# Sigmoids of a recurrent mixer written as hyperbolic tangents, and one transposition moved by one item

**Profiler page.** How to read it: one execution, slowest core, us unless ns; L and a number is a source line. 1 busy time by engine, 2 the same in 40 slices (tenths; PEclk the granted TensorE clock), 3 DMA queues, 4 the chain that set the end, 5 groups by cost and what they waited for, 6 DMA issues and landing times.

```text
span 3322.1 us, 46336 instructions
## 1 busy us (share of the span) xinstructions
PE 3163.7 (95%) x18494; PEld 2406.5 (72%) x18494; DVE 1974.0 (59%) x3362; ACT 1424.6 (43%) x2611; POOL 0.2 (0%) x4
## 2 busy tenths in 40 slices
PE   8988999999999998999999999899999999999878
PEld 7446666688888877778888666677745887787766
DVE  3635667657666666775554633577644576656575
ACT  2213555654333344553233532466521554444333
POOL 0000000000000000000000000000000000000000
PEclk9999999999999999999999855799999999999999
DMA  7510000042233255633333300000034334455545
GB/s 268 190 45 1 1 1 1 32 133 83 86 109 111 92 191 204 205 110 114 105 108 114 124 12 5 21 22 28 3 130 152 128 105 144 142 193 199 181 155 184
DMA packets 254519, 351.33 MB, mean 106 GB/s; under 512 B 12384, under 2 KB 142048, under 8 KB 251104
## 3 DMA queue, kind: packets, MB, share of 16 engines
q1 hardware_dynamic: 254304, 348.37, 31.3%
HBM read 263.91 MB, written 84.41 MB: 105 GB/s over the span
## 4 chain that ended last, share of the span: by engine, by line
PE 74%; DVE 11%; DMA 9%; issue 4%; ACT 2%; SPq 0%; DVEq 0%; ACTq 0%
PE ps L199 71%; DMA wr<-in_w_down 6%; DVE wl L407 3%; DMA hid<-ob 2%; PE ps L1573 1%; DVE NM L2430 1%; PE ps L935 1%; ACT wh L383 1%; DVE MM L3191 1%; DVE ob L1326 0%; DVE Yf L508 0%; PE ps L2875 0%; DMA wr<-hid 0%; DVE QT L2449 0%; DVE RT L2448 0%
## 5 line engine op out<-in xcount | busy, mean ns | idle before, releaser
L199 PE MATMUL ps<-ffn_h,wh 128*128 128x512 f32 x2176 | 672.8, 390 | 11.2 <-DVE ob L1326 8.0
L407 DVE TENSOR_TENSOR wl<-wr,wh 128x512 fp32r<-128x512 f32 x610 | 403.0, 687 | 279.4 <-ACT wh L383 276.8
L383 ACT ACTIVATE wh<-wr 128x512 fp32r<-128x512 f32 x610 | 364.1, 625 | 468.7 <-PE ps L199 270.0
L199 PEld LDWEIGHTS ps<-ffn_h,wh 128*128 128x128 f32 x2176 | 408.1, 188 | 100.4 <-DVE ob L1326 12.2
L199 PE MATMUL ps<-ffn_h,wl 128*128 128x512 f32 x1088 | 423.9, 390 | 0.0
L199 PE MATMUL ps<-in_h,wh 128*128 128x512 f32 x1200 | 370.9, 390 | 4.5 <-DVE Yf L837 4.5
L199 PE MATMUL ps<-wh,wh 128*128 128x512 f32 x756 | 302.7, 400 | 46.5 <-DVE wl L407 46.5
L199 PE MATMUL ps<-wl,wh 128*128 128x512 f32 x756 | 299.8, 397 | 0.0
L199 PE MATMUL ps<-wh,wl 128*128 128x512 f32 x756 | 299.7, 396 | 0.0
L199 PEld LDWEIGHTS ps<-in_h,wh 128*128 128x128 f32 x1200 | 225.7, 188 | 52.1 <-DVE Yf L837 4.9
L199 PEld LDWEIGHTS ps<-ffn_h,wl 128*128 128x128 f32 x1088 | 204.5, 188 | 42.9
(11 more groups left out here) (371 smaller groups left out, 5228.9 us busy)
## 6 DMA issues: line engine op xcount, KB each, us to landing
hid<-ob SPq DMA_DIRECT2D x174, 256.0 KB, 2.3
wr<-hid SPq DMA_DIRECT2D x84, 512.0 KB, 4.5
wr<-in_w_down SPq DMA_DIRECT2D x72, 512.0 KB, 3.7
wr<-in_w_up SPq DMA_DIRECT2D x54, 512.0 KB, 4.6
wr<-in_w_in SPq DMA_DIRECT2D x42, 512.0 KB, 5.1
kept<-ob SPq DMA_DIRECT2D x84, 256.0 KB, 2.0
late<-in_w_ada SPq DMA_DIRECT2D x16, 1024.0 KB, 7.4
wr<-in_w_out SPq DMA_DIRECT2D x32, 512.0 KB, 4.3
```

The lines of the kernel that those rows point to most:

```text
L199: return e.op.matmul(out, left, right, start=start, stop=stop, skip_group_check=True)
L383: e.op.activation(self.rows(s)[0], src, ACT.Copy).then_inc(*e.event(self.name + "_act", ("w_high", self.name, s)))
L407: e.op.tensor_tensor(lo, src, hi.bitcast(F32), ALU.subtract).then_inc(*e.event(self.name + "_dve", ("w_low", self.name, s), *done))
```

**Timings so far.**

| what | value |
|---|---|
| time, median of 3 runs (lowest to highest) | 3341.72 us (3333.16 to 3345.52) |
| the profiled execution's own time | 3323.86 us |
| its span in the trace | 3322.1 us |
| busy in the span: PE, DVE, ACT | 95%, 59%, 43% |
| chain of work that ended last: PE, DVE, DMA, issue, ACT | 74%, 11%, 9%, 4%, 2% |
| granted TensorE clock, mean of the span | 0.954 |
| ACT's table loads at the first sigmoid of a unit (L2900) | 8, 1283 ns each |
| tanh at L2815, between two exponentials of the attention | no table load before or behind it |

**Reference program.**

```python
p = p + (prev - p) * shift_mu
r, k, v, cw, ca, cg = jnp.split(p, splits, axis=-1)
w_log = -jax.nn.softplus(-(w0 + jnp.tanh(cw) @ w2)) - 0.5
decay = jnp.exp(-jnp.exp(w_log))          # = exp(-exp(-0.5) * sigmoid(w0 + tanh(cw) @ w2))
a = jax.nn.sigmoid(a0 + ca @ a2)
g = jax.nn.sigmoid(cg) @ g2
kk = k * k_k / |k * k_k|
k = k * (1.0 + (a - 1.0) * k_a)
# recurrence with rows r, decay, k, v, -kk, kk * a
...
gate_a = jax.nn.sigmoid(p_gate[..., :D_MODEL])
gate_b = jax.nn.sigmoid(p_gate[..., D_MODEL:])
```

**Change tried.** The sigmoids of the decay, the rate, the gate's hidden rows and the last two blocks of the gates become tanh of half the argument on ACT, by sigmoid(x) = 0.5 tanh(x/2) + 0.5. Halved biases are made once, in a small tile HV. The "times 0.5 plus 0.5" is done on DVE: as an instruction of its own for the decay (128x512 in each unit), for the gate's hidden rows (128x1024, once) and for the two gate blocks (once); for the rate it is folded into instructions that were there (`rate_k`, `b` and `bt`). Two further sigmoids of the projection (`from_bank`, `finish`) stay as they are. For the first unit alone (j == 0), the transposition `b_rows` and its copy, with all that follows in their lists, move by one step, on PE and on ACT.

```diff
     def last_scalar(self, e):
-        for what in ("p7", "p4"):
-            super().late_scalar(e, what, self.pairs - 1)
+        for b in self.last_blocks():
+            e.wait_ge(("summed", self.name, b), "gate_half")
+            m = b[0] - 26
+            e.op.activation(self.out(b), self.out(b), ACT.Tanh, scale=0.5, bias=self.after.HV[:, 12 + m:13 + m]).then_inc(
+                *e.event(self.name + "_act", ("last_tanh", b)))
+    def last_vector(self, e):
+        for b in self.last_blocks():
+            e.wait_ge(("last_tanh", b))
+            e.op.tensor_scalar(self.out(b), self.out(b), 0.5, 0.5, ALU.mult, ALU.add).then_inc(*e.event(self.name + "_dve", ("final", self.name, b)))
...
     def begin_scalar(self, e):
-        e.op.activation(self.SG[:, :], self.SG[:, :], ACT.Sigmoid).then_inc(*e.event("mix_act", "gate_hidden"))
+        e.op.activation(self.SG[:, :], self.SG[:, :], ACT.Tanh, scale=0.5).then_inc(*e.event("mix_act", "gate_tanh"))
...
     def begin_vector(self, e):
         self.shifted(e, 1, 13, self.SG, 0, 1024, ("gate_hidden",), True)
-        yield
+        for i, name in enumerate(("w0", "a0", "k_a")):
+            x = e.op.tensor_scalar(self.HV[:, 4 * i:4 * i + 4], self.k.vec(name, 0, 4), 0.5, None, ALU.mult)
+        x.then_inc(*e.event("mix_dve", "halves"))
+        e.op.tensor_scalar(self.HV[:, 12:28], self.k.vec("gate_b", 0, 16), 0.5, None, ALU.mult).then_inc(*e.event("mix_dve", "gate_half"))
+        yield
+        self.into.last_vector(e)
+        e.wait_ge("gate_tanh")
+        e.op.tensor_scalar(self.SG[:, :], self.SG[:, :], 0.5, 0.5, ALU.mult, ALU.add).then_inc(*e.event("mix_dve", "gate_hidden"))
         yield from self.enter_vector(e, 0)
...
     def enter_tensor(self, e, j):
         self.rows_tensor(e, j, "a_rows", ...)
         yield
+        if j == 0:
+            yield
         self.rows_tensor(e, j, "b_rows", ...)
...
     def enter_scalar(self, e, j):
-        e.op.activation(ld[:, :], k.out(("decay", j)), ACT.Sigmoid, bias=k.vec("w0", hp)).then_inc(*e.event("mix_act", ("read", ("decay", j))))
+        e.op.activation(ld[:, :], k.out(("decay", j)), ACT.Tanh, scale=0.5, bias=self.HV[:, hp:hp + 1]).then_inc(*e.event("mix_act", ("read", ("decay", j))))
...
-        e.op.activation(a_[:, :], k.out(("rate", j)), ACT.Sigmoid, bias=k.vec("a0", hp)).then_inc(*e.event("mix_act", ("read", ("rate", j))))
+        e.op.activation(a_[:, :], k.out(("rate", j)), ACT.Tanh, scale=0.5, bias=self.HV[:, 4 + hp:5 + hp]).then_inc(*e.event("mix_act", ("read", ("rate", j))))
...
         self.rows_copy(e, j, "a_rows", self.AV)
         yield
+        if j == 0:
+            yield
         self.rows_copy(e, j, "b_rows", self.Btm)
...
     def enter_vector(self, e, j):
+        e.wait_ge(("read", ("decay", j)))
+        e.op.tensor_scalar(ld[:, :], ld[:, :], 0.5, 0.5, ALU.mult, ALU.add).then_inc(*done("rate"))
         e.wait_ge(("read", ("rate", j)))
-        e.op.tensor_scalar(E2[:, :], a_[:, :], -1.0, k.vec("k_a", hp), ALU.add, ALU.mult).then_inc(*done("rate_k"))
+        e.op.tensor_scalar(E2[:, :], a_[:, :], -1.0, self.HV[:, 8 + hp:9 + hp], ALU.add, ALU.mult).then_inc(*done("rate_k"))
...
-        e.op.tensor_tensor(a_[:, :], a_[:, :], kk[:, :], ALU.mult).then_inc(*done("b"))
+        e.op.scalar_tensor_tensor(a_[:, :], a_[:, :], 1.0, kk[:, :], ALU.add, ALU.mult).then_inc(*done("b"))
...
-        e.op.tensor_tensor(self.Bt[:, sl], a_[:, :], E2[:, :], ALU.mult).then_inc(*done("bt"))
+        e.op.scalar_tensor_tensor(self.Bt[:, sl], a_[:, :], 0.5, E2[:, :], ALU.mult, ALU.mult).then_inc(*done("bt"))
```

More of the change, by code:

```diff
@@ L2622, in last_scalar, with last_blocks @@
     def last_scalar(self, e):
-        for what in ("p7", "p4"):
-            super().late_scalar(e, what, self.pairs - 1)
+        for b in self.last_blocks():
[3 more added lines that the diff above has]
+                *e.event(self.name + "_act", ("last_tanh", b)))
+    def last_blocks(self):
+        return [b for what in ("p7", "p4") for b in self.blocks(what, self.pairs - 1, 0) if what != "p2" and self.finishes(b[0])]
+    def last_vector(self, e):
+        for b in self.last_blocks():
+            e.wait_ge(("last_tanh", b))
+            e.op.tensor_scalar(self.out(b), self.out(b), 0.5, 0.5, ALU.mult, ALU.add).then_inc(*e.event(self.name + "_dve", ("final", self.name, b)))
     def last_store(self, e):
@@ L2728, in __init__ @@
         self.GC = k.sb("GC", [128, 16], 118.5)
+        self.HV = k.sb("HV", [128, 28], 118.75)
         self.WA = k.sb("WA", [128, 512], 204)
@@ L2898, in enter_scalar @@
         yield
-        e.wait_ge(("mm", ("decay", j)), ("sum_log", j - 1) if j else None)
-        e.op.activation(ld[:, :], k.out(("decay", j)), ACT.Sigmoid, bias=k.vec("w0", hp)).then_inc(*e.event("mix_act", ("read", ("decay", j))))
+        e.wait_ge(("mm", ("decay", j)), ("sum_log", j - 1) if j else "halves")
+        e.op.activation(ld[:, :], k.out(("decay", j)), ACT.Tanh, scale=0.5, bias=self.HV[:, hp:hp + 1]).then_inc(*e.event("mix_act", ("read", ("decay", j))))
         e.wait_ge(("mm", ("rate", j)), ("mm", ("b_rows", j - 1)) if j else None)
-        e.op.activation(a_[:, :], k.out(("rate", j)), ACT.Sigmoid, bias=k.vec("a0", hp)).then_inc(*e.event("mix_act", ("read", ("rate", j))))
+        e.op.activation(a_[:, :], k.out(("rate", j)), ACT.Tanh, scale=0.5, bias=self.HV[:, 4 + hp:5 + hp]).then_inc(*e.event("mix_act", ("read", ("rate", j))))
         yield
@@ L2968, in enter_vector @@
         e.op.scalar_tensor_tensor(k_[:, :], E2[:, :], 1.0, k_[:, :], ALU.add, ALU.mult).then_inc(*done("key"))
-        e.wait_ge("scan", ("read", ("decay", j)))
+        e.wait_ge("scan", ("rate", j))
         e.op.tensor_tensor_scan(L[:, :], self.SCM[:, :], ld[:, :], 0.0, ALU.mult, ALU.add).then_inc(*done("sum_log"))
```

**Predicted.** PE was taken to bound the attention, at half clock from about 1918 us. From 3341.7 us, about 70 us (66 for five heads, some 2 for transpositions, 1 to 3 for tanh) left about 3272; predicted 3273 us, range 3257 to 3340.

**Outcome.** Change in run time: -3.0%.

The changed kernel takes 3238.07 us (median of 4 runs, 3233.25 to 3238.88) beside 3337.44 us of the kernel before; the ratio is 0.9703, 95% interval 0.9667 to 0.9739. A second comparison on another chip gave 0.971 (0.967 to 0.975). The profiled executions differ by 85.0 us (spans 3322.1 and 3237.1 us).

What follows compares the result with a forecast made beforehand.

Steps and rivals of the forecast that it cites:

- the wait would go and the clock stay up: Second block's attention, first unit: with b_rows one item later, PE's 1.87 us wait goes and the clock is expected to stay up.
- Its reason for the clock: Attention before the wait: attention alone, with a head's boundary in it, was said to have run at full clock there.
- the main term: Attention behind the wait: about five heads at full instead of half clock, 5 x 13.2 = 66 us gained.
- The full-clock head: Attention before the wait: one head at full clock taken as 23.5 us, against 36.66 us at half clock.
- its sum of 3272 us: Whole kernel: 3341.7 us before, less about 70 us of gains, gives about 3272 us.
- the starting point: Whole kernel: the time of the kernel before, 3341.7 us, from which the gains were taken off.
- the raw rows would be fetched about 1 us later: Attention: the fetch of raw rows behind the last gate blocks' store starts about 1 us later, as their finish moves to DVE.
- The transpositions at the attention's end: End of the attention: the transpositions there give some 2 us more from the kept clock.
- The tanh half: Chunk units and attention: fewer table loads on ACT, some work moved to DVE; 1 to 3 us gained in all.
- The sigmoid's table loads: Chunk units: the load goes but gains nothing, since ACT stood idle 2.64 us soon behind it.
- The rival named as the strongest: Attention: clock falls anyway, at the raw-rows stall or a later head's boundary; DVE lengthens the chain; about 3345 us; slower 0.06.

**Why the prediction was right in its cause and wrong in its size.**

The main cause of the outcome is TensorE's clock in the second block's attention. In the kernel before, PE waits once for 1.87 us, because the first unit's transposition `b_rows` needs a PSUM bank that ACT empties in the same item; there the granted clock falls from 1.00 to 0.50 and stays there for some 190 us. With the transposition one item later the wait is gone and the five heads behind it take 104.5 us instead of 194.0 us. Four kernels show it from both sides, the last two in one execution each. The later transposition alone gives 0.9727 of the time before (0.9707 to 0.9746) where the clock is kept, which eight of its thirteen executions did (3226 to 3248 us); the tanh alone gives 1.0014 (0.9997 to 1.0032). One wait of 1.90 us put into the changed kernel a head later made it 3304.43 us, with every head behind it at half clock. Six products put into the slow heads of the kernel before brought it to 3249.78 us.

The prediction named this cause, and said that the wait would go and the clock stay up. That held. Its reason for the clock, that attention alone had run at full clock before the wait, was not in its rows: that head had the first unit's work beside it. That attention alone keeps full clock was a guess, and it came out. The prediction gave 3273 us with a lower bound of 3257; the kernel took 3238. The step that failed is the size of the main term, five heads at 13.2 us each, 66 us in all, which measured 89.5 us:

- The full-clock head was taken as 23.5 us, from a head that ran wholly at full clock in the kernel before. That head had the first unit's work beside it. A head with nothing beside takes 19.85 us. For the three middle heads this is 3 x 3.65 = 11 us more.
- The first and the last of the five heads were taken as 36.66 us at half clock. The one that holds the fall took 40.09 us and gave 19.4 us; the one at the end, with the drain of the attention behind it (43.9 us before, 24.2 us after), gave 19.7 us, where 13.2 us each were reckoned. That is 12.7 us more.

Of the 34 us by which its sum of 3272 us was too long, this term explains 23.5. Another 18 us lie in the starting point: a gain read from an execution of 3323.86 us was taken off a median of 3341.72 us, and what the longer executions of the kernel before lost no trace shows.

Against this stand 12.4 us that the sum didn't have: the first slow stretch, from about 1860 us, lasted longer in the traced execution of the changed kernel, so that heads 1 to 3, beside which the first unit is prepared, took 91.7 us instead of 79.3. PE waits there for 4.41 us in one piece, for DVE, which waits for the first unit's raw rows (4.61 us); in the kernel before, PE waited 1.81 us for ACT and 0.98 us for DVE. Most of the difference lies in when the clock came back. In all eleven traces it rose with one of two pairs of 128x512 products of the first unit: in eight with the first pair, as in the kernel before (1880.70 us), in three with the second alone, as in the changed kernel (1906.13 us). Whether the change has a share in that is open. Another execution of the same code needed 80.7 us for these heads, and of two executions of the later transposition alone one needed 78.9 us and the other 96.4 us; of the four traces with the tanh two are long (91.7 us, and 91.5 with the tanh alone), of the seven without it one. The forecast that the raw rows would be fetched about 1 us later held: 24.1 us behind the attention's first exponential instead of 22.8 us.

The transpositions at the attention's end were to give 2 us and gave 2.0 us (5.5 to 3.5 us). The tanh half was put at 1 to 3 us gained; its ratio alone, 1.0014, shows no gain. The sigmoid's table loads were to give nothing in the chunk units, since ACT waits for PE soon behind them. ACT has 11 loads of 1283 ns less, seven of them in the chunk units, and its waits for PE at the chunk's copies into M grew from 57.3 to 61.9 us; that stretch became 4.1 us shorter, 2.0 us of it in the turning.
The rival named as the strongest, that the clock falls anyway, didn't come about in the ten executions of the whole change (3223 to 3250 us). It may be what happened in the five of thirteen executions of the later transposition alone that took 3336 to 3352 us: their mean clock, 0.943 to 0.949, lies below that of most runs of the kernel before. An estimate: the traced execution in which the clock came back with the second pair took 3246 us, and with the 89.5 us of the late heads lost as well it would take 3336 us; so in the long ones the clock may not have come back with either pair, or have fallen again behind it. Where they lost it stays open, as none was traced, and with it whether the tanh half, with its fewer loads before the first unit's products, makes the kept clock steadier.

**What to carry to other kernels.**

Look at the granted clock by stretch before anything else in a stage that PE bounds: where it stands at 0.50 with PE shown as busy, go back to the window in which it fell and look for a wait there. Here a wait of 1.87 us cost 90 us, and the cure was to move the one instruction that waits, by two added steps. To size what the clock gives back, take a full-clock stretch that carries the same work as the slow one, and count the edges (the head that holds the fall, the drain at the end) from the trace as well. Take the gain off the time of the execution that was traced: here the median lay 18 us above it.

**What the runs showed of the hardware.**

A single PE wait of 1.86 to 1.90 us, in the middle of otherwise unbroken work, took the clock from 1.00 to 0.50, in the kernel before, in the kernel with the tanh alone and in the one with the added wait. At half clock the same attention, shown as busy for the whole of its windows, didn't bring it back for as long as it lasted (from 1920 to 2110 us in the kernel before); six 128x512 products in a row did. At full clock the same attention kept it, head after head. The late heads thus keep either level, by what came before.

The length of a wait alone does not tell whether the clock falls. In the input projection of the changed kernel, where 128x512 products stand on either side, waits of 2.32 us (ending at 1311.40) and 2.70 us (ending at 1326.19) left it at 1.00 in every window from 1305 to 1335 us. In one execution of the later transposition alone it fell to 0.50 near 1850 us, and the longest wait of PE in the 10 us before was 0.33 us. So the wait is shown as the cause for the late heads, in the four kernels that have it there, and not as a rule.

The Trainium skill (TensorE: Matmul & The Clock Gate, "Part 1: The HAM clock gate") says that the throttle has two ratios, for 1.2 and 2.4 GHz, and that activity releases it. The traces agree on the two levels (a window without a change of the clock reads 0.50 or 1.00); on the second point the measurement decides: 190 us in which PE is shown as busy did not release it.
